# Attention scores masked on TensorE, one key-value head per step, and a regrouped normalisation in the projection stage

### What does this kernel compute?

```python
def sink_attend(s, sinks, v, spec):
    sink = sinks.astype(jnp.float32).reshape(B_KV_HEADS, B_GROUP)[:, :, None, None]
    m = jnp.maximum(jnp.max(s, axis=-1, keepdims=True), sink)
    p = jnp.exp(s - m)
    denom = jnp.sum(p, axis=-1, keepdims=True) + jnp.exp(sink - m)
    return jnp.einsum(spec, (p / denom).astype(v.dtype), v)
...
    # swa_prompt: blocks of 128 queries against their own and the previous 128 keys
    s = jnp.einsum('bnqhgd,bnkhd->bnhgqk', qb, kk).astype(jnp.float32) * (B_HD ** -0.5)
    mask = (d >= 0) & (d <= WINDOW) & (kpos >= 0)
    s = jnp.where(mask[None, :, None, None], s, -jnp.inf)
    o = sink_attend(s, sinks, vv, 'bnhgqk,bnkhd->bnqhgd')
```

### What was edited?

In the projection, `mean` and `invert` become one `finish`, which VectorE does after all eight low tiles of the query input; ScalarE takes the root after all eight high tiles, and its third weight split moves ahead of both copies of turned cache keys. In the attention a step is now one key-value head with its four query heads. The mask is written into the PSUM slot by a product of an identity and the mask, both in fp32r, and the scores accumulate on it; VectorE takes the maximum and ScalarE the exponentials straight from PSUM. A slot is free again when the exponentials are done. The values of a step are one product of 512 columns per key block in place of two of 256.

```diff
--- before.py
+++ after.py
@@ -350,21 +350,13 @@
         act.wait_ge(self.mean_ready, 1)
         nc.scalar.activation(self.rstd, self.rstd, ACT.Sqrt).then_inc(self.root_ready, 1)
 
-    def mean(self, nc, dve, sums):
+    def finish(self, nc, c, dve, s):
 
         dve.wait_ge(self.summed, 1)
-        nc.vector.tensor_scalar(halves(self.rstd), sums, 1.0 / D, EPS, ALU.mult, ALU.add).then_inc(self.mean_ready, 1)
-
-    def invert(self, nc, dve):
-
+        nc.vector.tensor_scalar(halves(self.rstd), slot(c, s), 1.0 / D, EPS, ALU.mult, ALU.add).then_inc(self.mean_ready, 1)
         dve.wait_ge(self.root_ready, 1)
         nc.vector.reciprocal(self.rstd, self.rstd).then_inc(self.rstd_ready, 1)
         dve.wait_ge(self.rstd_ready, 1)
-
-    def finish(self, nc, c, dve, s):
-
-        self.mean(nc, dve, slot(c, s))
-        self.invert(nc, dve)
 
 
 def load_phase(nc, c, io, L, st):
@@ -2610,18 +2602,16 @@
                 inward.square(nc, c, act, k)
             split(1)
             for k in range(KT):
-                if k == KT // 2:
-                    inward.root(nc, act)
                 other.high(nc, c, act, k)
+            inward.root(nc, act)
             square(0)
             square(1)
             split(2)
             root(0)
             root(1)
+            split(3)
             for i in range(2):
                 take(f"cache{i}", (L.k_turned[:, 8 * i:8 * i + 8].rearrange("p (a m) k -> p a (m k)", a=2), wide))
-                if i == 0:
-                    split(3)
             take("v", (L.v_tok[:].rearrange("p (a m) d -> p a (m d)", a=2), wide))
             square(2)
             split(4)
@@ -2670,14 +2660,11 @@
             for k in inward.late:
                 inward.low(nc, c, dve, k)
             split(1)
-            inward.mean(nc, dve, slot(c, 3))
-            for k in range(KT // 2):
+            for k in range(KT):
                 other.low(nc, c, dve, k)
-            inward.invert(nc, dve)
+            inward.finish(nc, c, dve, 3)
             evict(0)
             evict(1)
-            for k in range(KT // 2, KT):
-                other.low(nc, c, dve, k)
             split(2)
             evict(2)
             invert(0)
@@ -2717,8 +2704,8 @@
 
 
     sem = lambda s: c.sem(f"attend_{s}")
-    (masked, scored, shifted, weighed, scaled, divided, turned, placed_act, placed_dve, valued, out_hi, out_lo, own) = (sem(s) for s in
-        ("masked", "scored", "shifted", "weighed", "scaled", "divided", "turned", "placed_act", "placed_dve", "valued", "out_hi",
+    (mask_ready, scored, shifted, weighed, scaled, divided, turned, placed_act, placed_dve, valued, out_hi, out_lo, own) = (sem(s) for s in
+        ("mask_ready", "scored", "shifted", "weighed", "scaled", "divided", "turned", "placed_act", "placed_dve", "valued", "out_hi",
          "out_lo", "own"))
     one_ready, one_copied, one_q, one_scores, one_max, one_exp, one_p, one_hi, one_out = (c.sem(f"one_{s}") for s in
         ("ready", "copied", "q", "scores", "max", "exp", "p", "hi", "out"))
@@ -2728,7 +2715,7 @@
     for step, after in (("one3", 13), ("one2", 9), ("one1", 6), ("one0", 3)):
         turns.insert(after, step)
     where = {x: i for i, x in enumerate(turns)}
-    at = lambda i: (i // 4, i // 2 % 2, i % 2)
+    at = lambda i: (i // BKV, i % BKV)
     blocks = lambda i: 1 if at(i)[0] == 0 else 2
     keys = lambda i: 128 * blocks(i)
     bank = lambda x: 2 * (where[x] % 2)
@@ -2739,11 +2726,8 @@
     probs = lambda i: L.probs[:, i % 3, :, 0:keys(i)]
     stat = lambda i, n: L.p_stat[:, i % 3, n]
     RAW, NEGM, SINK, DEN = range(4)
-    first = lambda i: 4 * at(i)[1] + 2 * at(i)[2]
-    factor = lambda i: L.q_sums[:, first(i):first(i) + 2, 2 * at(i)[0]:2 * at(i)[0] + 2].rearrange("p t g -> p g t")
-    sinks_of = lambda ap, i: ap.rearrange("p (j g t) -> p j g t", j=2, g=2)[:, at(i)[1], :, 2 * at(i)[2]:2 * at(i)[2] + 2]
-    square = lambda ap: ap.rearrange("p (g t) -> p g t", g=2)
-    half = lambda g: slice(g * HD, g * HD + HD)
+    factor = lambda i: L.q_sums[:, at(i)[1] // 2 * 4:at(i)[1] // 2 * 4 + 4, at(i)[0] * 2 + at(i)[1] % 2]
+    half = lambda i: slice(i % 2 * HD, i % 2 * HD + HD)
     out = lambda u: c.P[:, 6 + u % 2].rearrange("p (t q) -> p t q", t=GQ)
     x_at = lambda u: (slice(None), slice(4 * (u % 2), 4 * (u % 2) + 4), slice(u // 2 * 128, u // 2 * 128 + 128))
     ident = cols(c, CI)
@@ -2765,15 +2749,19 @@
                     pe.wait_ge({"one0": one_copied, "one1": one_scores, "one2": one_copied, "one3": one_out}[last],
                                {"one0": 2, "one1": 2, "one2": 4, "one3": 2}[last])
                 else:
-                    pe.wait_ge(masked, last + 1)
+                    pe.wait_ge(weighed, last + 1)
 
             def score(i):
-                blk, j, _ = at(i)
+                blk, kv = at(i)
                 wait_slot(i)
-                for t in range(2):
-                    for g in range(2):
-                        ins = pe.matmul(scores(i)[:, 2 * g + t], L.q[half(g), first(i) + t, blk * 128:(blk + 1) * 128],
-                                        L.kv[half(g), j, (blk + 1) * 128 - keys(i):(blk + 1) * 128], start=True, stop=True)
+                if i == 0:
+                    pe.wait_ge(mask_ready, 2)
+                for b in range(2):
+                    to = scores(i)[:, 2 * b:2 * b + 2]
+                    pe.matmul(to, L.ident_r[:], L.mask_r[:, :, 256 - keys(i):256], start=True, stop=False)
+                    for g in (2 * b, 2 * b + 1):
+                        ins = pe.matmul(scores(i)[:, g], L.q[half(kv), kv // 2 * 4 + g, blk * 128:(blk + 1) * 128],
+                                        L.kv[half(kv), kv // 2, (blk + 1) * 128 - keys(i):(blk + 1) * 128], start=False, stop=g % 2 == 1)
                 ins.then_inc(scored, 1)
 
             def turn(i):
@@ -2788,7 +2776,7 @@
                 ins.then_inc(turned, 1)
 
             def values(i):
-                blk, j, part = at(i)
+                blk, kv = at(i)
                 u = i // 2
                 pe.wait_ge(placed_act, i + 1)
                 if blk:
@@ -2796,11 +2784,8 @@
                 if i % 2 == 0 and u >= 2:
                     pe.wait_ge(out_lo, u - 1)
                 for k in range(blocks(i)):
-                    for g in range(2):
-                        kv = 2 * j + g
-                        ins = pe.matmul(c.P[half(g), 6 + u % 2, 256 * part:256 * part + 256],
-                                        L.v_tok[:, blk - blocks(i) + 1 + k, kv * HD:(kv + 1) * HD],
-                                        L.probs_t[:, i % 2, k, 256 * g:256 * g + 256], start=(k == 0), stop=(k == blocks(i) - 1))
+                    ins = pe.matmul(c.P[half(i), 6 + u % 2], L.v_tok[:, blk - blocks(i) + 1 + k, kv * HD:(kv + 1) * HD],
+                                    L.probs_t[:, i % 2, k], start=(k == 0), stop=(k == blocks(i) - 1))
                 ins.then_inc(valued, 1)
 
             def one_step(x):
@@ -2856,9 +2841,11 @@
         def _(act):
             def weigh(i):
                 act.wait_ge(shifted, i + 1)
+                if i >= 3:
+                    act.wait_ge(turned, i - 2)
                 for g in range(GQ):
-                    nc.scalar.activation(probs(i)[:, g], probs(i)[:, g], ACT.Exp, bias=stat(i, NEGM)[:, g:g + 1],
-                                         scale=factor(i)[:, g // 2, g % 2:g % 2 + 1], accum_out=stat(i, DEN)[:, g:g + 1])
+                    nc.scalar.activation(probs(i)[:, g], scores(i)[:, g], ACT.Exp, bias=stat(i, NEGM)[:, g:g + 1],
+                                         scale=factor(i)[:, g:g + 1], accum_out=stat(i, DEN)[:, g:g + 1])
                 nc.scalar.activation(stat(i, SINK), stat(i, SINK), ACT.Exp).then_inc(weighed, 1)
 
             def take_turned(i):
@@ -2871,6 +2858,7 @@
                 act.wait_ge(valued, 2 * u + 2)
                 nc.scalar.activation(c.x_hi[x_at(u)], out(u), ACT.Copy).then_inc(out_hi, 1)
 
+            nc.scalar.activation(L.mask_r[:], cols(c, CMASK, 256).unsqueeze(1).broadcast_to([128, 2, 256]), ACT.Copy).then_inc(mask_ready, 1)
 
             def one_step(x):
                 a, b2 = one(x)
@@ -2909,16 +2897,12 @@
                 if i >= 3:
                     dve.wait_ge(divided, i - 2)
                 dve.wait_ge(scored, i + 1)
-                if i >= 3:
-                    dve.wait_ge(turned, i - 2)
-                mask = cols(c, CMASK + 256 - keys(i), keys(i)).unsqueeze(1).broadcast_to([128, GQ, keys(i)])
-                nc.vector.tensor_tensor(probs(i), scores(i), mask, ALU.add).then_inc(masked, 1)
-                dve.wait_ge(masked, i + 1)
-                chain.link(nc.vector.tensor_reduce(stat(i, RAW), probs(i), AX, ALU.max))
-                raw, less, sink = (square(stat(i, n)) for n in (RAW, NEGM, SINK))
-                chain.link(nc.vector.tensor_tensor(raw, raw, factor(i), ALU.mult))
-                chain.link(nc.vector.scalar_tensor_tensor(less, raw, -1.0, sinks_of(L.sinks_less[:], i), ALU.mult, ALU.min))
```

(10 more changed lines are left out.)

### Where does the old version spend its time?

How to read it: one execution, slowest core, us unless ns; L and a number is a source line. 1 busy time by engine, 2 the same in 40 slices (tenths; PEclk the granted TensorE clock), 3 DMA queues, 4 the chain that set the end, 5 groups by cost and what they waited for, 6 DMA issues and landing times. The chain is left out here.

```text
span 1593.4 us, 31857 instructions
## 1 busy us (share of the span) xinstructions
PE 1470.3 (92%) x13262; PEld 1317.6 (83%) x13262; DVE 915.8 (57%) x1212; ACT 650.4 (41%) x1107; POOL 208.3 (13%) x217
## 2 busy tenths in 40 slices
PE   7999989999889999999999997659879999999994
PEld 6999978889789999999999997448867777777773
DVE  5676534755565444444344754653366767676776
ACT  5343534442143322222232522543434556565661
POOL 0111024654011000000011100220011000000002
PEclk8999999999889999999999996779979999999997
DMA  6678240000352333331333540004147888888886
GB/s 177 234 264 280 70 120 2 2 3 3 111 166 56 106 94 91 85 99 56 107 91 113 161 109 4 1 1 133 61 122 242 284 288 294 288 294 269 274 282 240
DMA packets 169741, 226.13 MB, mean 142 GB/s; under 512 B 11272, under 2 KB 134689, under 8 KB 169545
## 3 DMA queue, kind: packets, MB, share of 16 engines
q1 hardware_dynamic: 160246, 191.44, 38.5%
q0 software_dynamic: 8512, 30.48, 5.3%
q10 hardware_dynamic: 862, 2.50, 0.4%
HBM read 188.78 MB, written 37.88 MB: 142 GB/s over the span
## 5 line engine op out<-in xcount | busy, mean ns | idle before, releaser
L276 DVE TENSOR_TENSOR w_lo<-w_raw,w_hi 128x2048 fp32r<-128x2048 f32 (+1 forms) x71 | 153.9, 2172 | 90.8 <-ACT w_hi L268 90.8
L268 ACT ACTIVATE w_hi<-w_raw 128x2048 fp32r<-128x2048 f32 (+1 forms) x71 | 128.1, 1810 | 123.1 <-PE P L221 118.0
L221 PE MATMUL P<-xf_hi,w_hi 128*128 128x260 f32 x704 | 141.8, 282 | 2.0 <-DVEq L1764 1.2
L221 PE MATMUL P<-xf_hi,w_lo 128*128 128x260 f32 x704 | 141.9, 283 | 0.0
L221 PE MATMUL P<-xf_lo,w_hi 128*128 128x260 f32 x704 | 141.7, 283 | 0.0
L221 PEld LDWEIGHTS P<-xf_hi,w_hi 128*128 128x128 f32 x704 | 108.5, 188 | 2.6 <-issue 1.4
L221 PEld LDWEIGHTS P<-xf_hi,w_lo 128*128 128x128 f32 x704 | 108.5, 188 | 0.0
L221 PEld LDWEIGHTS P<-xf_lo,w_hi 128*128 128x128 f32 x704 | 108.2, 188 | 0.0
L221 PE MATMUL P<-xa_hi,w_hi 128*128 128x260 f32 x512 | 103.9, 284 | 2.7 <-DVE xa_lo L319 2.7
L221 PE MATMUL P<-xa_hi,w_lo 128*128 128x260 f32 x512 | 103.9, 285 | 0.0
L221 PE MATMUL P<-xa_lo,w_hi 128*128 128x260 f32 x512 | 103.7, 284 | 0.0
(11 more groups left out here) (550 smaller groups left out, 3323.4 us busy)
## 6 DMA issues: line engine op xcount, KB each, us to landing
raw_more_moe<-in_moe_w_gu_dram SPq DMA_DIRECT2D x64, 512.0 KB, 5.6
w_raw<-in_moe_w_gu_dram SPq DMA_DIRECT2D x64, 512.0 KB, 5.8
w_raw<-in_dense_w_gu_dram SPq DMA_DIRECT2D x44, 512.0 KB, 4.6
expert_out<-zeros POOLq DMA_DIRECT2D x40, 512.0 KB, 4.1
w_raw<-in_a_w_in_dram SPq DMA_DIRECT2D x32, 512.0 KB, 5.1
raw_more_moe<-in_moe_w_down_dram SPq DMA_DIRECT2D x32, 512.0 KB, 5.2
w_raw<-in_moe_w_down_dram SPq DMA_DIRECT2D x32, 512.0 KB, 4.8
w_raw<-in_dense_w_down_dram SPq DMA_DIRECT2D x16, 384.0 KB, 4.0
```

Of the source, the lines that this page charges most:

```text
L221: ins = nc.tensor.matmul(out[:, b], w, x[:, b * HALF:(b + 1) * HALF], start=(first and n == 0), stop=(last and n == 2))
L268: ins = nc.scalar.activation(hi, raw, ACT.Copy)
L276: ins = nc.vector.tensor_tensor(lo, raw, hi.bitcast(F32), ALU.subtract)
```

### How long did it take before?

| what | value |
|---|---|
| median of three runs | 1596.45 us (1595.18 to 1600.54) |
| profiled execution | 1595.18 us, span 1593.4 us |
| TensorE busy | 1470.3 us (92%) |
| VectorE busy | 915.8 us (57%) |
| ScalarE busy | 650.4 us (41%) |
| GpSimd busy | 208.3 us (13%) |
| mean granted clock of TensorE | 0.945 |

### What was predicted before the run?

TensorE was taken to bound the projection, and a loop of waits, with no engine full, the attention. 1596.5 us plus 4 for the projection and 2 net for the attention gave 1602.5 us, range 1592 to 1614.

### Did it help?

The edit cost 1.5% of the run time.

The changed kernel takes 1620.51 us (median of four runs, 1618.44 to 1623.49) against 1596.34 us (median of four): ratio 1.0148, 95% interval 1.0124 to 1.0173, so about 24 us slower.

The account below looks back on a forecast made before the run.

Parts of the forecast that it names:

- +2 us net for the attention stage: Attention stage: +6 us over six loops at full clock, much of it given back by a rising clock, leaving +2 us.
- six loops: Attention: waits from exponentials through transposes, values and scores back again, closed once in two steps; +6 us over six.
- In the projection, about 4 of 5 us count: Projection: TensorE waits about 2 us for a square and 3 us for a cache copy; 4 of 5 us count.
- Scores +0.9 and values +0.8 us a step: Attention, TensorE: products on one half of the array run one after the other, scores +0.9 us, values +0.8 us.
- The mask product adds 0.5 us: Attention, TensorE: writing the mask by a product adds about 0.5 us, an estimate taken as half of 1.04 us.
- No engine is full; a loop bounds the stage and gains +1 us, over six loops +6: Attention: a loop of waits sets the pace; 2.2 us added less 1.2 us spared is +1 us a loop, +6 over six.
- The 1.23 us spared on VectorE: Attention: the change takes the mask addition, 1.23 us, off VectorE, set against TensorE's added time on the loop.
- The clock rises and gives much of it back: Attention: the clock, 0.71 over the stage, rises with a fuller TensorE and gives back much of +6 us, leaving +2.
- Slots come free only after the exponentials: Attention: score slots are released only once the exponentials are done; named beside the loop's +1 us, with no separate size.

### Why was the prediction wrong?

The main cause of the 24 us is that a step now takes one key-value head instead of two heads of each of two. With the heads paired again and the rest of the change kept, the kernel took 0.9982 of the time before (0.9971 to 0.9994) in place of 1.0148, and the attention stage 105.4 us in place of 122.8: that part costs about 1.7%, some 26 us. A small share of it can belong to the order of the mask products, which that run put back too (an estimate below). The regrouping and the split order in the projection cost 5.9 us by themselves, and the mask on TensorE, alone and with the heads paired, gained 9.8 us.

The step that failed is the +2 us net for the attention stage, made of +6 us for six loops at full clock and some -4 us for a rising clock. The attention part alone took 1.0067 of the time before, +10.7 us, and in the profiled execution of the whole change the stage grew by 11.2 us, with the higher clock already in it; the output projection behind it grew by 2.8 us more. The steps of the forecast one by one:

**"In the projection, about 4 of 5 us count": right in mechanism, somewhat small.** TensorE waited 1.80 us for the square of the first evicted tile and 3.00 us for the first cache copy, almost as forecast (2 and 3). None of it went into later slack: the regrouping with the new split order, alone, made the stage 105.8 us instead of 99.2 and the kernel 5.9 us slower; the split order alone cost 3.2 us of the stage. The rest is the clock: right behind the 3.00 us wait, the granted clock averaged 0.62 over 3.8 us where it had been 1.00, and the stretch from the second cache transposes to the next side product grew from 3.75 to 5.34 us. With only the 3.00 us wait, and not the 1.80 us one ahead of it, this did not happen.

**"Scores +0.9 and values +0.8 us a step": right.** Products on the upper and the lower half of the partitions, issued in turn, run side by side: four score products, 8 records, took 1.0 us; all on one half they took 1.92. Values went from 1.02 to 1.86 us. The Trainium skill, TensorEngine Tiling (Array Packing), section Key Properties, says that different tiles of the array load weights and multiply in parallel. This trace agrees, with these numbers.

**"The mask product adds 0.5 us": too small in this order.** Between half-height score products each of the two mask products of a step takes 0.43 us and the scores grow from 0.96 to 1.06 a pair: 2.97 us against 1.92 with the mask on VectorE, so +1.05. Issued together ahead of all scores the two took 0.66 us; an estimate for unpaired heads in that order is 0.66 + 1.92 = 2.58 us, 0.39 less a step, and no run tested it. The Trainium skill, TensorEngine Tiling (Array Packing), section Key Properties, says that a change of the tiling mode drains TensorE. The changed kernel has four such changes in a step's scores and the other order two, and the trace agrees in direction, though no run separates the drain from the rest.

**"No engine is full; a loop bounds the stage and gains +1 us, over six loops +6": this step failed.** The forecast let TensorE's added time count only on the loop of waits from step to step and set the 1.23 us spared on VectorE against it. But TensorE does the products of every step in program order, and its own time went from about 3.05 to 5.86 us a step at full clock, +2.8. Over nine full steps in the middle of the stage it had been busy 41.8 of 64.9 us; an estimate of 41.8 + 9 x 2.8 = 67 us is already more than the stretch. Measured were 67.6 us busy in a stretch of 71.3, 95%: there TensorE itself sets the pace, and its waits for GpSimd in the stage shrank from 31.4 to 4.5 us. Over the whole stage its busy time grew by 39 us, from 73.0 to 112.4; 28 us of it filled idle time (38.6 us before, 10.5 us after) and 11 us lengthened the stage. Of these 6.4 us lie in the nine middle steps and 2.0 at the end of the stage; the other 2.8 lie at its start, ahead of the six loops, where the forecast put nothing. How often a step's products count on the loop while TensorE still has idle time is not shown: with the heads unpaired and the mask left on VectorE, the same nine steps took 71.3 us too, with TensorE busy 53.0.

**The 1.23 us spared on VectorE** were worth something only with the heads paired. There the mask on TensorE took the kernel to 0.9939 and the nine steps from 64.9 to 59.3 us; with unpaired heads the kernel took 1.0066 with the mask on VectorE and 1.0067 with it on TensorE. So the costs of parts could not be added: about +11 and -9.8 us alone, but +11 together. That this comes from TensorE being full (95% of the nine steps, against 74% with the mask on VectorE) fits the traces. The dearer order of the mask products, by the estimate above 0.39 us a step, adds to it, and the two were not separated.

**"The clock rises and gives much of it back": only in part.** It rose from 0.72 to 0.82 in the attention of the profiled execution, and the stage still grew by 11.2 us. With unpaired heads alone it stayed at 0.73 with TensorE 23 us busier. The full-clock figures above are also the best ones: over the first 24 to 26 us of the stage the clock averaged 0.55 before and 0.56 after, near its lower level, where TensorE's work costs nearly twice as much (two value products of the changed kernel took 1.97 us at the lower level and 1.07 at full clock); mask and scores of the first three steps took 10.1 us there, against 3.2 for the scores before. And the output projection, the same work, ran at 0.79 instead of 1.00 and took 15.0 us in place of 12.2.

**"Slots come free only after the exponentials"** was a true but small cost: with the mask on TensorE and the heads paired, TensorE waited for them four times, 3.0 us in all, in a kernel that was faster. In the changed kernel it shows no such wait.

What stays open: the projection part costs 5.9 us alone, and 7 us between the whole change with paired heads and the mask move alone (0.9982 and 0.9939), but about 13 us between the whole change and its attention part (1.0148 and 1.0067). The profiled executions show only 6.1 us of that in the projection. The attention stage with unpaired heads took 122.8 us in one execution and 128.3 us in another with the same instructions there, at clocks of 0.82 and 0.78, so the spread of the clock is of the size of the gap; whether it explains it was not settled.

### What carries over to other kernels?

When products contract over only 64 rows, or write only 64, issue those of the two halves in turn; putting a whole step on one half doubles their time on TensorE (here 1.0 to 1.9 us for scores and for values). Moving an addition from VectorE to TensorE paid here only while TensorE had idle time in that stage: judge the stage after all parts of the change, not part by part. Before a loop of waits is taken as what bounds a stage, add the new work of an in-order engine over all steps to its busy time and compare the sum with the length of the stretch (here 67 us of work for 64.9 us). And look at what stands ahead of a copy that another engine waits for: one weight split ahead of one copy cost 3 us that never came back.

### What was not expected of the hardware?

- In the projection a 3.0 us wait of TensorE behind one of 1.8 us was followed by a stretch near half clock (0.62 over 3.8 us); a 3.0 us wait alone was not.
- An fp32r product of 512 columns took 0.43 us between products of half height and 0.33 us when two of them stood together (0.66 us for both).
- In the attention stage TensorE busy 96 us of 124.6 (heads unpaired, mask on VectorE) was granted no higher clock (0.73) than busy 73 us of 111.6 before (0.72).
